# Moving slab splits, constant derivation, the residual and the last gelu in a two-layer hybrid decoder step on one core

## The edit

Nothing is computed differently; instructions move to other places, and one operation is cut in two. In seven parts:

1. In step 7 of the recurrence ACT no longer takes the gelu straight from PSUM. It first copies the two `y` units with their bias into `z` (`gelu_in`), ahead of `xc_hi`, and takes one gelu over both in SBUF after the last root. DVE's last multiplication waits for it by a new semaphore, `s_gelu`.
2. The second slab that is split in an odd step stands earlier: on ACT ahead of `xc_hi`, on DVE between `gated` and the root's wait in `recur`.
3. The first part of `derive` runs right after the vectors have arrived, ahead of the second half's `x_lo`; ACT's small exp runs ahead of its first copy of u. The gates' slab and the next one are split after the first convolution.
4. POOL does six of the eight tiles of the first `residual0` at the start, the other two in step 1, and half 1's two at a time in steps 2 to 5. DVE waits for the count of all 16.
5. In `tiles`, the four slab splits stand one place later each, and the first pair of the norm has neither a square nor a split beside it on ACT.
6. In `mlp`, the norm's statistics of half 1 come ahead of the splits of slabs 4 and 5, and slabs 6 and 7 are split after the hidden units 1 and 2 on ACT, 2 and 3 on DVE; all four multiplications by the deviation come last.
7. At the end of `mlp(0)` one qkv slab is split with each of the last four tiles, and POOL makes half 0's residual after half 1's squares.

The diff, cut to its core:

```diff
@@ scalar: the recurrent steps
+            def gelu_in(t):
+                A(z[:, 1, t, :], unit(mark[("y", 7)] + t)[:, :HW], ACT.Identity, bias=V("b_y", 6 + t))\
+                    .then_inc(s_evA, 1)
             for s in range(8):
+                if s == 0:
+                    act.wait_ge(s_sp, 1)
+                    A(tiny[:, 2, :], tiny[:, 1, :], ACT.Exp, scale=-1.0).then_inc(s_spe, 1)
                 copy_u(s, 0)
...
                 if s >= 1:
                     last = chain(s - 1)
+                if h == 1:
+                    split(next_jobs(s)[1:2])
+                if s == 7:
+                    act.wait_ge(s_plo, 6)
+                    for t in range(2):
+                        gelu_in(t)
                 act.wait_ge(s_conv, s + 1)
...
-                gelu(s, 0)
-                gelu(s, 1)
-                split(next_jobs(s)[1:])
+                if s < 7:
+                    gelu(s, 0)
+                    gelu(s, 1)
+                split(next_jobs(s)[1 + h:])
             chain_hi(6)
             split(range(job_at[("o", 0, 1)][0], job_at[("o", 0, 1)][0] + 4))
             chain_root(7, chain(7))
+            act.wait_ge(s_evA, read_by(mark[("y", 7)] + 2, "A"))
+            A(z[:, 1, :, :HW], z[:, 1, :, :HW], ACT.Gelu_apprx_tanh).then_inc(s_gelu, 1)
             chain_hi(7)
@@ scalar: tiles, mlp
                 def beside(t):
-                    square(L, 1, 3 + t)
-                    split(late[t:t + 1])
+                    if t:
+                        square(L, 1, 2 + t)
+                        split(late[t - 1:t])
...
+                square(L, 1, 6)
                 square(L, 1, 7)
+                split(late[3:])
...
+                norm_stats(2 * l, 1)
                 split(range(j0 + 4, j0 + 6))
-                norm_stats(2 * l, 1)
-                split(range(j0 + 6, j0 + 8))
-                for q in range(4):
-                    up(l, q)
+                up(l, 0)
+                up(l, 1)
+                split([j0 + 6])
+                up(l, 2)
+                split([j0 + 7])
+                up(l, 3)
                 norm_apply(2 * l, 1)
...
                 for m in range(4, KT):
-                    if l == 0 and m >= 6:
-                        split([gj + m - 6])
+                    if l == 0:
+                        split([gj + m - 4])
                     square(L, 1, m)
-                if l == 0:
-                    split([gj + 2, gj + 3])
@@ vector
+            derive_in()        # the five first operations
+            derive_series()    # waits s_spe; six operations
             for s in range(8):
                 if s == 0:
                     x_split(1)
-                    split([4])
-                split(next_jobs(s)[:1])
+                else:
+                    split(next_jobs(s)[:1])
...
                 if s == 0:
+                    split([4])
                     derive()           # the eleven last operations
+                    split(next_jobs(0)[:1])
                     dve.wait_ge(s_vec, 32)
                 if s:
                     gated(s - 1)
+                    if h == 1:
+                        split(next_jobs(s)[1:2])
                     recur(s - 1)
-                split(next_jobs(s)[1:])
+                split(next_jobs(s)[1 + h:])
@@ vector: recur
-                dve.wait_ge(s_evA, read_by(mark[("y", s)] + 2, "A"))
+                if s < 7:
+                    dve.wait_ge(s_evA, read_by(mark[("y", s)] + 2, "A"))
+                else:
+                    dve.wait_ge(s_gelu, 1)
@@ vector: mlp
-                split(range(j0 + 4, j0 + 6))
                 norm_stats(2 * l, 1)
...
+                def rest():
+                    for q in range(1, 4):
+                        up(l, q)
+                        if q > 1:
+                            split([j0 + 4 + q])
...
+                norm_apply(2 * l, 1, sums, after_centre=lambda: (split([j0 + 4, j0 + 5]), up(l, 0)), after_root=rest)
...
                 for m in range(4, KT):
-                    if l == 0 and m >= 6:
-                        split([gj + m - 6])
                     add_tile("down", L, 1, m)
+                    if l == 0:
+                        split([gj + m - 4])
@@ gpsimd
-            residual0(0)
+            residual0(0, range(6))
...
-                if s == 0:
-                    residual0(1)
+                if s == 1:
+                    residual0(0, range(6, 8))
+                elif 2 <= s < 6:
+                    residual0(1, range(2 * s - 4, 2 * s - 2))
...
-                residual(L, 0)
+                if l:
+                    residual(L, 0)
                 for m in range(KT):
                     add_square(L, 1, m)
+                if l == 0:
+                    residual(L, 0)
                 residual(L, 1)
```

40 lines of the change are left out of this document (16 added, 24 removed).

## What the kernel has to compute

```python
y  = gelu(x @ w_y + b_y)                       # gate branch
u  = x @ w_x + b_x
xc = conv_b + sum(conv_w[k] * shifted(u, k))   # width 4, causal
r  = sigmoid(xc @ w_ga + b_ga);  gi = sigmoid(xc @ w_gi + b_gi)   # 8 blocks of 128
a  = exp(-8 * r * softplus(-lam))
h  = scan(h = a * h + sqrt(1 - a*a) * gi * xc)
x  = layer_norm(alpha * x + (h * y) @ w_out + b_out)
x  = layer_norm(alpha * x + relu(x @ w_up)**2 @ w_down)
# layer 1: q, k, v = x @ w_qkv; windowed softmax with sinks; @ w_o; the same norm and MLP
```

## The kernel as it stood

| | |
|---|---|
| time, median of 3 runs | 1191.35 us (1190.14 to 1192.63) |
| the profiled execution's own time | 1190.43 us |
| its span (first to last instruction) | 1188.6 us |
| busy share of the span | PE 95%, DVE 58%, ACT 44%, POOL 13% |
| HBM | 83 GB/s over the span |
| mean granted clock of PE | 0.972 of full |
| chain that ended last | PE 80%, DVE 8%, ACT 6%, POOL 2%, issue 2% |

### Its profile

One profiled execution on the slowest core, in us unless ns is written; L12 is line 12 of the kernel. 1 busy time (PEld: TensorE's weight loads), 2 busy tenths in 40 slices (PEclk: granted clock), 3 DMA queues, 4 the chain that ended last, 5 costly groups with the idle time before them and its releaser, 6 DMA issues.

```text
span 1188.6 us, 23125 instructions
## 1 busy us (share of the span) xinstructions
PE 1128.6 (95%) x8783; PEld 1101.3 (93%) x8783; DVE 683.7 (58%) x1277; ACT 522.7 (44%) x1009; POOL 153.3 (13%) x205
## 2 busy tenths in 40 slices
PE   7899798999999999999899889989999999999994
PEld 7899798999999999999899558989999999999994
DVE  6888787545354463546742981675453544635566
ACT  5899836424132242233654991364242232422333
POOL 3222131000100000001310681210000000000024
PEclk9999898999999999999899798999999999999998
DMA  7222303133341240422121120041230422403202
GB/s 254 81 80 90 125 1 125 43 118 103 113 141 55 86 127 19 136 71 72 49 94 42 53 73 19 8 129 53 96 124 18 141 71 71 141 18 124 71 2 75
DMA packets 51468, 98.42 MB, mean 83 GB/s; under 512 B 4448, under 2 KB 20256, under 8 KB 51392
## 3 DMA queue, kind: packets, MB, share of 16 engines
q1 hardware_dynamic: 50720, 94.81, 25.0%
q0 software_dynamic: 400, 2.21, 0.5%
q10 hardware_dynamic: 288, 0.59, 0.1%
HBM read 95.06 MB, written 3.56 MB: 83 GB/s over the span
## 4 chain that ended last, share of the span: by engine, by line
PE 80%; DVE 8%; ACT 6%; POOL 2%; issue 2%; DMA 1%; SPq 0%; POOLq 0%; DVEq 0%; ACTq 0%
PE bank L1327 18%; PE bank L1328 18%; PE bank L1329 18%; PE bank L1493 5%; PE bank L1495 5%; PE bank L1494 5%; ACT w_hi L476 2%; PE bank L1405 2%; PE bank L1407 2%; PE bank L1406 2%; DVE w_lo L793 1%; POOL w_lo L1304 1%; PE bank L1575 1%; DMA stage<-w_y 1%; DVE xc_odd L923 1%
## 5 line engine op out<-in xcount | busy, mean ns | idle before, releaser
L1327 PE MATMUL bank<-x_hi,w_hi 128*128 128x288 f32 (+1 forms) x1360 | 395.4, 291 | 6.3 <-DVE w_lo L793 6.3
L1328 PE MATMUL bank<-x_lo,w_hi 128*128 128x288 f32 (+1 forms) x1360 | 393.7, 290 | 0.0
L1329 PE MATMUL bank<-x_hi,w_lo 128*128 128x288 f32 (+1 forms) x1360 | 391.5, 288 | 0.0
L1327 PEld LDWEIGHTS bank<-x_hi,w_hi 128*128 128x128 f32 x1360 | 257.3, 189 | 7.8 <-DVE w_lo L793 7.2
L1329 PEld LDWEIGHTS bank<-x_hi,w_lo 128*128 128x128 f32 x1360 | 258.0, 190 | 0.0
L1328 PEld LDWEIGHTS bank<-x_lo,w_hi 128*128 128x128 f32 x1360 | 257.4, 189 | 0.1
L793 DVE TENSOR_TENSOR w_lo<-stage,w_hi 128x1024 fp32r<-128x1024 f32 x162 | 197.7, 1234 | 58.1 <-ACT w_hi L476 58.1
L476 ACT ACTIVATE w_hi<-stage 128x1024 fp32r<-128x1024 f32 x170 | 172.1, 1049 | 117.4 <-PE bank L1329 112.3
L648 ACT ACTIVATE relu<-bank 128x256 f32<-128x256 f32 (+1 forms) x128 | 51.0, 398 | 355.7 <-PE bank L1329 329.1
L1328 PE MATMUL bank<-m_lo,w_hi 128*128 128x288 f32 (+1 forms) x608 | 176.0, 289 | 0.0
L1327 PE MATMUL bank<-m_hi,w_hi 128*128 128x288 f32 (+1 forms) x608 | 175.4, 288 | 0.0
(11 more groups left out here) (188 smaller groups left out, 1525.6 us busy)
## 6 DMA issues: line engine op xcount, KB each, us to landing
stage<-w_up SPq DMA_DIRECT2D x64, 512.0 KB, 4.0
stage<-w_down SPq DMA_DIRECT2D x64, 512.0 KB, 3.6
stage<-w_qkv SPq DMA_DIRECT2D x10, 512.0 KB, 4.6
stage<-w_x SPq DMA_DIRECT2D x8, 512.0 KB, 5.2
stage<-w_y SPq DMA_DIRECT2D x8, 512.0 KB, 4.4
stage<-w_out SPq DMA_DIRECT2D x8, 512.0 KB, 4.4
stage<-w_o SPq DMA_DIRECT2D x8, 512.0 KB, 3.8
y_t<-acc SPq DMA_DIRECT2D x8, 144.0 KB, 1.9
```

Source lines behind the costliest of these rows:

```text
L1327: mm(out, wh, xh, start=(k == 0), stop=False)
L1328: mm(out, wh, xl, start=False, stop=False)
L1329: ins = mm(out, wl, xh, start=False, stop=(k == last))
```

## Forecast, written ahead of the run

PE, busy 95% of 1188.6 us, bounds the kernel; only waits and clock can change. Terms of 12.7, 5.0 and 4.5 make 22.2 us, less 0.8 for small waits: 1170 us predicted, own range 1163 to 1176.

## Measured

Faster: a run takes 1.2% less time than it did.

The changed kernel takes 1176.96 us (median of 4 runs, 1176.43 to 1177.92) where the kernel before takes 1191.23 us in the same session (1190.14 to 1192.63). The ratio is 0.988, with a 95% interval of 0.9863 to 0.9898: 14.3 us less, where about 21 were forecast. The profiled execution took 1176.43 us at a span of 1174.6 us; the mean granted clock is 0.982 of full (before 0.972). The busy shares changed little: PE 95%, DVE 59%, ACT 45%, POOL 15%.

A forecast was written before the change was run, and what follows sets the result against it.

The forecast's parts named there:

- rival (a): Recurrence: its chain isn't moved, as residual collisions and derive cost their full 4.5 and 5.3 us; 1175 us, chance 0.14.
- (b): MLP starts, both layers: late slabs cost 4.0 us each plus low clock, 9 to 10 us less gain, 1180; chance 0.12.
- up to half 1's sums, layer 0: Recurrence through half 0's column sums: 7.2 us gained (bounds 3 and 11), 5.7 plus a raise of 1.5.
- MLP start: From half 1's sums to the first down units: slabs 6 and 7 late, new waits of 1.2 us per layer.
- qkv place: End of mlp(0) and the qkv projection: waits and low clock shrink, gain 5.0 us (bounds 3 and 7).
- small waits in the recurrence: Steps 5 to 7: PE runs under 1 us behind ACT's bank reads; 0.8 us taken off the gain.
- The recurrence: Parts 2, 3, 4: w_lo waits end, ACT and DVE about 5 us ahead at step 7 (2.5 to 7.5).
- The last gelu: Part 1, output projection: PE starts near 122.3 us with 3.5 us of wait, then waits 3 to 5 us at half 0's sums.
- Rival (d): Output projection: ACT isn't free when the y units end, PE starts hardly earlier; 1171 to 1172 us, within the forecast's 0.70.
- Layer norms: Part 5: the sum_b waits go, 4.01 + 2.7 us gained in layer 0, 4.01 + 1.7 us in layer 1.
- End of mlp(0): Part 7, qkv groups: the 5.24 and 2.3 us go, 2.5 us of wait at the second group; gain 5.0 us.
- The sum by the full block: Recurrence: by the skill's exclusion rule each residual holds DVE for its full length, 4.5 us; total gain 3.0 us less.

The follow-up runs named there:

- without the residual: The changed kernel without POOL's eight residual operations of half 1 in steps 2 to 5: 1175.21 us, ratio 0.9871 against the kernel before.

## Looking back

### Why the prediction came out as it did

The direction was right, and so were most mechanisms. The time, 1176.96 us, lies just outside the forecast's own range of 1163 to 1176 and inside the wider one of 1161 to 1180, which had room for rival (a) and part of (b). The gain came out 7.4 us smaller than the sum. By its own terms, with the measured values from the table of equal matmuls:

```
term                              predicted   measured
up to half 1's sums, layer 0         7.2         3.7
sums of half 1, layer 0              6.7         6.7
MLP start, layer 0                  -1.2        -3.1
qkv place                            5.0         3.3
attention                            0           0.5
sums of half 1, layer 1              5.7         5.9
MLP start, layer 1                  -1.2        -3.0
small waits in the recurrence       -0.8     in the first row
sum                                 21.4        14.0
```

Nothing was moved in the attention; its 0.5 us are the difference of two executions. Three terms were too high by 3.5, 3.7 (the two MLP starts) and 1.7 us, and nothing of size made up for them.

*The recurrence.* DVE and ACT were to come 3.7 us earlier into step 2 and to be ahead by 5 us at step 7. The recurrences in steps 1, 3 and 5 are 3.3 us ahead, and that in step 7 is 4.4 us ahead: 126.22 against 130.62. The 1.5 us for the residual measured 1.36. What was too large was the shortening of the cycle, 1.0 us per two steps: without the residual it is 0.5, 0.6 and 1.4, 2.4 in all where the sum has 3.0. So 3.7 + 3.0 - 1.5 became 3.35 + 2.4 - 1.36. DVE's slab took 2.47 us at its new place, not 1.22. The timelines of DVE and of POOL in step 1:

```profile
37.04 2.47 DVE L813 TENSOR_TENSOR w_lo<-stage,w_hi 128x1024 fp32r<-128x1024 f32 x1
```

```profile
37.00 1.43 POOL L1268 TENSOR_TENSOR xc_lo<-xc_odd,xc_hi 128x576 fp32r<-128x576 f32 x1 [11.04 <-ACT xc_hi L588]
38.42 2.85 POOL L1249 TENSOR_SCALAR acc<-acc,vecs 128x256 f32<-128x256 f32 x2
```

POOL's `xc_lo` runs beside the slab, and then the residual beside its end and the recurrence. So that the slab is hidden by a wait of 1.79 us holds only for an undisturbed one.

*The last gelu.* PE started at 123.29 with 3.83 us of wait, where 122.3 and 3.5 were forecast. It was ready for the sums at 152.65 us, not at 149.8: the prediction took 1.6 us of clock off this stretch, but low clock followed the shorter wait too (0.69 from 123.29 to 126.70 us), and the gain was 9.9 us ahead of the stretch and 9.8 behind it. So the wait at the sums was 2.9 us instead of 3 to 5. The last product came at 146.13 us, 5.1 earlier than before instead of 6.3. The squares of half 0 ended at 156.15 instead of 155.0. The timeline of POOL, the row that answers to the earlier trace rows:

```profile
150.13 6.02 POOL L1284 TENSOR_TENSOR sumsq_a<-sqt,sumsq_a 128x256 f32<-128x256 f32 x7
```

It has the same 6.02 us. The step that failed most stands here: "I raise this by 1.5 us, since ... POOL's rhythm can close up". It closed up by nothing. And the clock behind the wait was priced at 1.6 us, "the smallest cost of such a window in rows 2"; it took some 2.8 of the gain at once and 3.7 us stayed of 6.5. So 7.2 became 3.7 by the 1.5 us of the raise, 0.8 us of a later chain (6.5 us of gain behind the waits, for 7.3) and 1.2 us more of clock. Rival (d) says that the chain and not PE's start decides when the sums run. With part 1 undone it was PE that came last there, 3.7 us later, and yet next to nothing was lost up to the MLP. Of a table load's drain nothing is seen again. The timeline of ACT in step 7:

```profile
124.26 1.28 ACT L532 ACT_TABLE_LOAD   x1
125.55 0.63 ACT L532 ACTIVATE th_r<-th_r 128x512 f32<-128x512 f32 x1
```

The root starts 1.29 us behind its load's start.

*Layer norms.* 6.7 and 5.9 against 6.7 and 5.7: both terms hold, and part 5 alone shows that they belong to it.

*MLP start.* The step that failed is the sum of DVE's operations up to slab 6, "13.0 us, for a k that PE wants at 12.1". It was right as far as it goes: waits of 0.40 and 0.35 us for slabs 6 and 7, with which PE lost 1.4 us up to there by the starts of equal matmuls, for 1.2 forecast. It stopped one step too early. Behind the slabs all four multiplications, ACT's `x_hi` and two low parts stand ahead of the accumulations that free PE's next banks. PE's wait for these, 1.32 us, cost 1.5 us more from start to start, and the clock stayed at 1.00. Rival (b) had put 4.0 us and low clock on this place, 5.7 in all; the 3.1 us lie between it and the forecast's 1.2. Against the experiments the balance is worse still: the old order costs 1.2 to 1.4 us here, so part 6 is a loss of 3.5 us by the equal matmuls and of 4.8 us by the medians.

*End of mlp(0).* 5.24 us became 1.80 us and not nothing. PE waits there for DVE's reading of the sixth tile of half 1, not for a slab, at 575.00 us. The 2.5 us at the second group measured 1.54, with no low clock. But the 2.3 us of clock behind the first wait did not go, as the prediction had it: low clock followed the 1.80 us as well. The same window in the changed kernel and, for the same wait of 1.80 us, in the kernel with part 1 undone:

```profile
575.00:579.00 4.00, 4.00 (x21) 4.00 (x22) 3.93 (x7) 2.57 (x5) 3.54 (x2) 0.57 0.74 191
```

```profile
575.00:579.00 4.00, 4.00 (x35) 4.00 (x35) 3.93 (x7) 2.57 (x4) 3.71 (x2) 1.00 0.82 232
```

So up to the first group's end the place gave 4.0 us, 3.4 of wait and only 0.6 of clock, less 0.7 at the second group: the term is 3.3 instead of 5.0. With full clock PE comes 1.5 us earlier to the second group and waits there for DVE instead. What the prediction hadn't priced is POOL: moved behind the squares, its residual runs beside DVE's statistics and subtraction (0.9 us), and the squares themselves run beside DVE's low parts, which took 1.30 us each where the same operation takes 0.69 us alone. The timeline of DVE:

```profile
563.69 0.69 DVE L1037 TENSOR_TENSOR x_lo<-acc,x_hi 128x512 fp32r<-128x512 f32 x1
...
567.71 1.30 DVE L1037 TENSOR_TENSOR x_lo<-acc,x_hi 128x512 fp32r<-128x512 f32 x1
```

The Trainium skill's rule ("SBUF — State Buffer", Who interferes with whom), that a VectorE instruction with two SBUF inputs and a GpSimd instruction that reads SBUF exclude each other, agrees with this: two multiplications of the residual took 2.85 us at 38.42, where DVE's slab still ran, 1.45 us at the same place with part 2 undone, where no slab stood, and 1.13 us in the earlier trace rows. So DVE and POOL do not meet at semaphores alone. The sum by the full block, 4.5 us for the recurrence, was too much: 1.36 us was measured. The two numbers for the residual show that POOL is held up as well, and not only DVE.

### What to carry to other kernels

Where two kernels run the same matmuls in the same order, subtract the starts of equal matmuls: it shows at once which stretch gained and which gave back. An edit that lets the bounding engine arrive earlier is worth what the next wait leaves of it: part 1 gave next to nothing ahead of a wait for the column sums, and 3.4 to 5.2 us once those sums stood one unit later. So ask of each move first what the engine meets next, and move that too. And when an order is rewritten so that operands are ready sooner, follow it through to the operations that free the buffers.

### What the runs showed of the hardware

The same pair of waits at the column sums, 2.06 + 0.80 us in the changed kernel and 2.10 + 0.80 us with part 6 undone, was followed by low clock of different length. The window of the latter:

```profile
156.90:163.70 6.80, 6.80 (x42) 6.80 (x41) 5.22 (x9) 1.24 (x3) 1.00 (x2) 0.75 0.01 4
```

It has 42 matmuls in the same 6.8 us where the changed kernel has 35, at a mean clock of 0.75 instead of 0.61. A wait of 1.54 us at 590.62 was followed by none (the clock is 1.00 from 591.0 to 594.4 us), one of 2.84 us at the same matmul with part 1 undone by 0.55 in the same window. And the wait of 1.80 us at the first qkv group was followed by 0.57 in one kernel and by 1.00 in the other, as shown above. Behind waits of 1.5 to 3 us the clock thus cost between nothing and 2.8 us, the fall of the gain from 6.5 to 3.7 us behind the column sums, and an estimate should carry both ends. What picks the one or the other stays open.

That part 1 gives next to nothing up to the MLP in one kernel and keeps nearly all in another, by the same edit, was the largest surprise of the case.
